# Activation and key transposes by DMA instead of TensorE in an eight-core encoder layer

**Profiler page.** How to read it: one execution, slowest core, us unless ns; L and a number is a source line. 1 busy time by engine, 2 the same in 40 slices (tenths; PEclk the granted TensorE clock), 3 DMA queues, 4 the chain that set the end, 5 groups by cost and what they waited for, 6 DMA issues and landing times.

```text
span 2245.6 us, 46021 instructions; the slowest of 8 cores (2233.1 to 2245.6 us)
## 1 busy us (share of the span) xinstructions
PE 2112.3 (94%) x17065; PEld 1149.6 (51%) x17065; DVE 1037.8 (46%) x1992; ACT 1187.2 (53%) x2217; POOL 212.8 (9%) x297
## 2 busy tenths in 40 slices
PE   3999999999899999999788789999999999999998
PEld 1565666565556656656454444444444444444444
DVE  2455555555555565564654443333333333333332
ACT  2566666665888888988687622223232322223222
POOL 2222222222101111110000000000000000000000
PEclk9999999999999999999998999999999999999999
DMA  9522222221535556452463721111112111111101
GB/s 286 137 86 81 95 95 86 82 94 65 108 75 105 108 111 123 86 101 60 93 152 95 158 73 67 47 66 47 67 47 66 48 66 48 57 56 47 61 20 58
DMA packets 104808, 192.10 MB, mean 86 GB/s; under 512 B 42945, under 2 KB 63762, under 8 KB 103698
## 3 DMA queue, kind: packets, MB, share of 16 engines
q1 hardware_dynamic: 63746, 153.49, 20.2%
q0 software_dynamic: 40848, 35.66, 11.3%
HBM read 164.28 MB, written 60.49 MB: 100 GB/s over the span
## 4 chain that ended last, share of the span: by engine, by line
PE 86%; DMA 5%; DVE 4%; issue 2%; ACT 2%; SPq 0%; POOL 0%; DVEq 0%; ACTq 0%; POOLq 0%
PE ps L990 20%; PE ps L977 20%; PE ps L755 13%; PE ps L957 10%; PE ps L1008 6%; PE ps L872 5%; PE ps L746 3%; DMA s_wst<-win 2%; ACT s_PT L1037 1%; DMA x1s<-s_xre 1%; PE ps L735 1%; PE ps L1013 1%; PE ps L906 1%; PE ps L773 1%; DVE s_accS L1488 1%
## 5 line engine op out<-in xcount | busy, mean ns | idle before, releaser
L1037 ACT ACTIVATE s_PT<-ps,s_k_btab 128x1024 bf16<-128x1024 f32 (+1 forms) x544 | 568.1, 1087 | 118.4 <-PE ps L1008 95.0
L977 PE MATMUL ps<-s_fT,s_Wup 128*128 128x512 bf16 (+1 forms) x2304 | 454.9, 359 | 15.7 <-DVE s_fT L1541 12.7
L990 PE MATMUL ps<-s_Wdn,s_upT 128*128 128x512 bf16 (+1 forms) x2112 | 460.9, 379 | 0.0
L957 PE MATMUL ps<-s_KV,s_PT 128*128 128x130 bf16 x4224 | 342.8, 224 | 19.3 <-DVE s_accS L1488 16.9
L977 PEld LDWEIGHTS ps<-s_fT,s_Wup 128*128 128x128 bf16 x2304 | 208.5, 98 | 258.2 <-issue 19.2
L755 PE MATMUL ps<-s_Win,s_hT 128*128 128x512 bf16 (+1 forms) x1320 | 322.1, 388 | 16.5 <-POOL s_Win L1606 16.5
L990 PEld LDWEIGHTS ps<-s_Wdn,s_upT 128*128 128x128 bf16 (+1 forms) x2112 | 206.4, 98 | 243.1
L1193 ACT ACTIVATE s_rst<-ps 128x512 f32<-128x512 f32 (+1 forms) x288 | 158.7, 556 | 308.2 <-PE ps L977 302.8
L957 PEld LDWEIGHTS ps<-s_KV,s_PT 128*128 128x128 bf16 x4224 | 252.9, 99 | 125.4 <-issue 120.0
L1553 DVE TENSOR_TENSOR s_upT<-s_rst 128x512 bf16<-128x512 f32 (+1 forms) x288 | 183.0, 640 | 267.1 <-ACT s_rst L1193 266.9
L1008 PE MATMUL ps<-s_qT,s_KV 64*128 64x256 bf16 (+1 forms) x2176 | 214.4, 276 | 12.1 <-ACT s_PT L1037 9.5
(11 more groups left out here) (184 smaller groups left out, 1970.2 us busy)
## 6 DMA issues: line engine op xcount, KB each, us to landing
s_xin<-xp SPq DMA_DIRECT2D x32, 512.0 KB, 3.3
s_x1r<-x1s SPq DMA_DIRECT2D x32, 512.0 KB, 4.7
s_xres<-x1s SPq DMA_DIRECT2D x32, 512.0 KB, 4.7
yp<-s_yf SPq DMA_DIRECT2D x32, 512.0 KB, 2.9
s_wst<-win SPq DMA_DIRECT2D x5, 2048.0 KB, 22.5
s_xre<-xp SPq DMA_DIRECT2D x19, 512.0 KB, 4.2
x1s<-s_xre SPq DMA_DIRECT2D x19, 512.0 KB, 3.1
kp<-s_kf SPq DMA_DIRECT2D x32, 256.0 KB, 3.1
```

What stands on the lines that cost most here:

```text
L957: ins = pe.matmul(bank[6 + qt][:, s * VW:(s + 1) * VW], lhsT=pt[:, s, q0:q0 + 128], rhs=Vat(h, 2 * m + t), start=m == 0 and t == 0 and s == 0,
L977: ins = pe.matmul(bank[b][:, 0:ntk], lhsT=Wup[:, kc, c_ * 128:(c_ + 1) * 128], rhs=fT[gp % 2][:, kc, 0:ntk], start=kc == 0, stop=kc == 7, ...
L990: ins = pe.matmul(bank[b][0:nt, :], lhsT=upT[:, c_, kk * 128:kk * 128 + nt], rhs=Wdn[c_ // 8][:, c_ % 8, n * 512:(n + 1) * 512], start=c_ ...
L1037: act.activation(out=PT[n % NPT][:, :, 0:w], in_=ps[:, 2 + 2 * sl:4 + 2 * sl, 0:w], func=AF.Exp, bias=C["btab"][:, bi:bi + 1])._wait_ge(S[ ...
```

**Timings so far.**

| what | value |
|---|---|
| time, median of 3 runs | 2245.41 us (2243.75 to 2247.09) |
| the profiled execution: its own time; span of the slowest core | 2247.16 us; 2245.6 us |
| spans of the 8 cores; mean granted TensorE clock | 2233.1 to 2245.6 us; 0.980 to 0.982 of full speed |
| busy: TensorE matmuls, ScalarE, VectorE, GpSimd | 2112.3 us (94%), 1187.2 (53%), 1037.8 (46%), 212.8 (9%) |
| chain that ended last: TensorE, DMA, VectorE, ScalarE | 86%, 5%, 4%, 2% |
| busy share of the 16 DMA engines: SyncE's queue, GpSimd's queue | 20.2%, 11.3% |
| from issue to landing: 128 KB load of `qT`, 128 KB load of `oc` from `gsc`, 512 KB load of `xin` | 3.0, 3.5, 3.3 us |

**Reference program.**

```python
def layer_forward(x, S0, past_k, past_v, start, lam_init, ...):      # D_MODEL = 1024
    h = rms(x, g_pre_mix)
    z = h @ w_in                                  # 1024 x 3088
    q_g, k_g, v_g, r_g, a_g, q_d, k_d, v_d = jnp.split(z, SPLITS, axis=-1)
    gate = log_sigmoid(a_g @ w_gate_up + b_gate) / GLA_TAU
    S_new, o_g = gla_scan(S0, qg, kg, vg, gg)     # 4 heads, gated linear attention
    o_g = rms(o_g, g_gla_out) * silu(rg)
    # 4 heads of block-causal attention (chunks of 64); sample rows also see 2048 cached keys
    o_d = diff_attend(qd, keys, vals, q_pos, k_pos, lam, slopes)   # softmax1 - lam * softmax2
    o_d = rms(o_d, g_subln) * (1.0 - lam_init)
    o = concatenate([o_g, o_d], axis=-1)          # 512 + 512 columns
    x = x + rms(o @ w_out, g_post_mix)
    f = rms(x, g_pre_ffn)
    f = square(relu(f @ w_ff_up)) @ w_ff_down     # 1024 -> 4096 -> 1024
    x = x + rms(f, g_post_ffn)
    return x, kd, vd, S_new
```

**Change tried.** Five kinds of transposes become DMA transposes issued by SyncE, straight into the SBUF tiles that the matmuls read: x rows from tile 3 on (TD), prompt keys (KD), output-projection rows (the linear-attention half from DRAM in GL, the attention half in WT), sample keys (SK, one for each unit) and MLP rows (FT). Their PSUM copies by VectorE go. GpSimd scales the prompt keys by 0.125 where VectorE's copy did. The sample units stand at fixed steps, 26 apart from step 14, instead of being merged into the W events; `FILL` is 0.28 instead of 0.32; GpSimd issues loads of MLP weight pieces only when the attention step that precedes them in the list is done, and loads the cached keys of a unit ahead of its values. The last transposes of x and of MLP rows stand earlier in the order. The diff, cut:

```diff
 def front_events():
...
+    t = lambda o: "T" if o < DT else "TD"        # DT = 3
     for i in range(NT + 1):
         j = i - 1
-        seq = [("A", i), ("XA", i + 1), ("QK", i), ("C", i), ("KV", j), ("V", i), ("U", j), ("U2", j), ("R", i), ("XB", i + 1),
-               ("F", j), ("RA", i), ("D", i), ("RB", i), ("K2", i), ("DB", i), ("O", j), ("Q2", i), ("OR", j), ("T", i + 1),
+        seq = [("A", i), ("XA", i + 1), ("QK", i), ("C", i), ("KV" if j == 0 else "KD", j), ("V", i), ("U", j), ("U2", j), ("R", i), ("XB", i + 1), (t(i + 1) if i + 1 >= DT else "", i + 1),
+               ("F", j), ("RA", i), ("D", i), ("RB", i), ("K2", i), ("DB", i), ("O", j), ("Q2", i), ("OR", j), (t(i + 1) if i + 1 < DT else "", i + 1),
                ("OB", j), ("V2", i), ("E", i)]
...
-    return [("W0", o), ("W1", o), ("W2", o), ("WB", o)]
+    return [("W1", o), ("W2", o), ("WB", o)]
...
+UNIT_STEPS = 26
+UNIT_FIRST = 14
+def sample_events():
...
     for m in range(16):
+        n = UNIT_FIRST + UNIT_STEPS * m
+        put(n, ("SK", m))
+        put(n + 6, ("SS", m))
+        put(n + 7, ("SX", m))
+        put(n + 12, ("SP", m))
...
-FILL = 0.32
-UNITS = [1, 1, 2, 1, 2, 1, 2, 2, 2, 2, 1]
+FILL = 0.28
...
+            for i_, o in enumerate(w_order[:-2]):
+                if o not in wt_step and n >= w_ready[o] and (i_ < 2 or w_order[i_ - 2] in w2_done):
+                    wt_step[o] = n
+                    tl.append(("WT", o, 0, True, 0.0))
...
+                if cur[0][0] == "W1" and cur[0][2] == 0 and (cur[0][1] not in wt_step or n < wt_step[cur[0][1]] + 4):
+                    break
...
             if k < len(tiles):
-                ev += [("DN", 2 * tiles[k]), ("DN", 2 * tiles[k] + 1)]
+                ev += [("DN", 2 * tiles[k])]
             if k < len(nxt):
                 ev += [("FT", nxt[k])]
+            if k < len(tiles):
+                ev += [("DN", 2 * tiles[k] + 1)]
...
 # TensorE
             elif kind == "A":
                 nt = ntok(o)
-                freed(pe, ("T", o))
+                transposed(pe, o)
...
-            elif kind == "W0":
...
-                for kc in range(8):
-                    ins = pe.transpose(bkb[b][:, kc, 0:nt], ocs(o)[0:nt, kc * 128:(kc + 1) * 128], ident[0:nt, 0:nt])
-                full(ins, b)
             elif kind in ("W1", "W2"):
...
-                    freed(pe, ("W0", o))
+                    if o == 0:
+                        pe.wait_ge(S["glz"], 16)
+                    else:
+                        pe.wait_ge(S["gl%d" % slot[o]], 16 * (nth[o] + 1))
+                    otd_wait(pe, o)
+                ob = 4 * (posW[o] % 2)
                 for kc in range(2 * k, 2 * k + 2):
-                    ins = pe.matmul(bank[b][0:nt, :], lhsT=oT[:, kc, 0:nt], rhs=Wout[:, kc, n * 512:(n + 1) * 512],
+                    ins = pe.matmul(bank[b][0:nt, :], lhsT=glT(o)[:, kc, :] if kc < 4 else oT[:, ob + kc - 4, 0:nt], rhs=Wout[:, kc, n * 512:(n + 1) * 512],
...
             elif kind == "UP":
...
-                    for t in tiles:
-                        freed(pe, ("FT", t))
+                    pe.wait_ge(S["ftd"], 16 * (FFN_POS[tiles[-1]] + 1))
...
 # GpSimd
+                    pool.tensor_scalar(kb[:, :], kf[o % 2][:, :], 0.125, None, ALU.mult).then_inc(S["kb"], 1)
...
             elif kind == "WU":
...
+                pool.wait_ge(S["pv"], seen)
...
 # SyncE
             elif kind == "GL":
...
-                    sp.dma_start(out=ocs(o)[:, 0:512], in_=rows(gsc, o)).then_inc(S["gl%d" % slot[o]], 16)
+                        done(sp, ("W2", TILES[4 * nth[o] - 4 + slot[o]]))
+                    sp.dma_start_transpose(out=glT(o), in_=rows(gsc, o)).then_inc(S["gl%d" % slot[o]], 16)
...
+            elif kind == "TD":
+                sp.wait_ge(S["xn"], o + 1)
+                done(sp, ("V2", o - 2))
+                sp.dma_start_transpose(out=hT[o % 2][:, :, :], in_=xn[o % 2][:, :]).then_inc(S["htd%d" % (o % 2)], 16)
+            elif kind == "KD":
...
+                sp.wait_ge(S["kb"], o + 1)
+                sp.dma_start_transpose(out=KV[:, :, (o - 1) * 128:o * 128], in_=kb[:, :]).then_inc(S["kvd"], 16)
+            elif kind == "WT":
...
+                if i >= 2:
+                    done(sp, ("W2", ord_W0[i - 2]))
+                ob = 4 * (i % 2)
+                sp.dma_start_transpose(out=oT[:, ob:ob + 4, 0:ntok(o)], in_=ocs(o)[0:ntok(o), 512:1024]).then_inc(
+                    S["otd%d" % (i % 2)], 16)
+            elif kind == "SK":
+                m = o
+                sp.wait_ge(S["ks%d" % (m % 2)], 16 * (m // 2 + 1))
+                if m >= 1:
+                    done(sp, ("SS", m - 1))
+                sp.dma_start_transpose(out=kTs[:, :, :, :].rearrange("p a h n -> p (a h) n"),
+                                       in_=ksb[m % 2][:, :, :].rearrange("p a n -> p (a n)")).then_inc(S["ktd"], 16)
+            elif kind == "FT":
...
+                sp.wait_ge(S["fxn"], i + 1)
+                sp.dma_start_transpose(out=fT[gp % 2][:, :, q * 128:q * 128 + ntok(o)],
+                                       in_=fxn[0:ntok(o), :]).then_inc(S["ftd"], 16)
```

More of the change, by code:

```diff
@@ L127 @@
 SUBS = {"W1": 4, "W2": 4, "SP": 2}
-COST = {"KV": 0.45, "U": 0.45, "F": 0.25, "O": 0.7, "W0": 0.5, "W1": 0.435, "W2": 0.435, "SK1": 0.45, "SK2": 0.45,
-        "SS": 0.5, "SP": 0.45, "SSN": 0.5, "SPN": 0.25, "FT": 0.5, "UP": 1.73, "DN": 6.9}
+COST = {"KV": 0.45, "U": 0.45, "F": 0.25, "O": 0.7, "W1": 0.435, "W2": 0.435,
+        "SS": 0.5, "SP": 0.45, "SSN": 0.5, "SPN": 0.25, "UP": 1.73, "DN": 6.9}
 def expand(events):
@@ L158 @@
 GAP_FILL = 0.45
+DT = 3
 def front_events():
     ev = [("XA", 0), ("XB", 0), ("T", 0)]
+    t = lambda o: "T" if o < DT else "TD"
     for i in range(NT + 1):
         j = i - 1
-        seq = [("A", i), ("XA", i + 1), ("QK", i), ("C", i), ("KV", j), ("V", i), ("U", j), ("U2", j), ("R", i), ("XB", i + 1),
-               ("F", j), ("RA", i), ("D", i), ("RB", i), ("K2", i), ("DB", i), ("O", j), ("Q2", i), ("OR", j), ("T", i + 1),
+        seq = [("A", i), ("XA", i + 1), ("QK", i), ("C", i), ("KV" if j == 0 else "KD", j), ("V", i), ("U", j), ("U2", j), ("R", i), ("XB", i + 1), (t(i + 1) if i + 1 >= DT else "", i + 1),
+               ("F", j), ("RA", i), ("D", i), ("RB", i), ("K2", i), ("DB", i), ("O", j), ("Q2", i), ("OR", j), (t(i + 1) if i + 1 < DT else "", i + 1),
                ("OB", j), ("V2", i), ("E", i)]
         for kind, o in seq:
-            if 0 <= o <= NT and (kind != "U2" or o == 0):
+            if kind and 0 <= o <= NT and (kind != "U2" or o == 0):
                 ev.append((kind, o))
@@ L175, in back_events, with put @@
 def back_events(o):
-    return [("W0", o), ("W1", o), ("W2", o), ("WB", o)]
-def sample_jobs():
-    jobs = []
-    for m in range(16):
[L183 to L211, removed]
+    return [("W1", o), ("W2", o), ("WB", o)]
+UNIT_STEPS = 26
+UNIT_FIRST = 14
+def sample_events():
+    ev = {}
+    def put(n, *e):
+        ev.setdefault(n, []).extend(e)
+    for m in range(16):
+        n = UNIT_FIRST + UNIT_STEPS * m
[3 more added lines that the diff above has]
+        put(n + 12, ("SP", m))
+    n = UNIT_FIRST + UNIT_STEPS * 15 + 16
+    put(n, ("SSN", 0))
+    put(n + 1, ("SXN", 0))
+    for b in range(4):
+        put(n + 4 + b, ("SPN", b))
+    put(n + 9, ("SE", 0))
+    put(n + 11, ("SR", 0))
+    return ev, n + 11
 def tile_fill(p, q):
@@ L237, in place_residual_loads @@
 def place_residual_loads(tl):
-    order = [e[1] for e in tl if e[0] == "W0"]
+    order = [e[1] for e in tl if e[0] == "WT"]
     buf, _ = residual_buffers(order)
@@ L265, in timeline @@
         tl.insert(k, ("WL", i, 0, True, 0.0))
-    k = max(i for i, e in enumerate(tl) if e[0] == "T")
+    k = max(i for i, e in enumerate(tl) if e[0] == "TD")
     tl.insert(k + 1, ("QL", 0, 0, True, 0.0))
@@ L275, in timeline @@
     back = []
-    sample = sample_jobs()
     for gi in range(NG - 1):
@@ L279, in timeline @@
         w = tile_fill(p, q)
[L280 to L283, removed]
         back.append((last_of[gi] + 9, place_rows(expand(w), p, q)))
-    assert not sample
     back.append((end0 + 20, expand(back_events(0) + [("WC", 0)])))
@@ L291, in at_step @@
         timed.setdefault(n, []).extend(expand(list(evs)))
-    for i, e in enumerate(("KV", "U", "F", "O")):
+    sample, sr = sample_events()
+    for n, ev in sample.items():
+        at_step(n, *ev)
+    at_step(sr + 10, ("GL", 0), ("SF", 0))
+    at_step(sr + 13, ("SG", 0))
+    for j in range(8):
+        at_step(sr + 6 + 7 * j, ("WU", j))
+    at_step(sr + 62, ("WU", 12))
+    at_step(sr + 69, ("WU", 13))
+    for i, e in enumerate(("KD", "U", "F", "O")):
         at_step(i, (e, NT))
@@ L308, in timeline @@
     done = 0.0
-    hold = 0
     cur = []
+    w_order = [e[1] for _, w in back for e in w if e[0] == "W1" and e[2] == 0] + TILES[-2:]
+    w_ready = {o: n0 for n0, w in back for e in w for o in [e[1]] if e[0] == "W1"}
+    wt_step = {}
+    w2_done = set()
+    pend = []
+    closed = True
```

(144 more changed lines are left out.)

19 lines of the change are left out of this document (4 added, 15 removed).

**After the run.** The edit cost 1.8% of the run time.

The changed kernel is slower: the ratio to the kernel before is 1.0177, with a 95% interval of 1.0155 to 1.0199, which is 2280 to 2290 us against 2245.41. Three of its five runs took 2337 to 2567 us, with the cores of one die at a lower granted clock; the comparison leaves them out.

What follows compares the result with a forecast made beforehand. TensorE was taken to bound the kernel wherever the change acts, with ScalarE next in attention. The sum was 2245 - 91.7 - 10 + 26, about 2170 us, with a range of 2110 to 2260.

Steps and rivals of the forecast that it cites:

- 91.7 us of TensorE transposes gone: TensorE busy time removed: x 18.7 us, prompt keys 12.9, output-projection rows 21.1, sample keys 19.5, MLP rows 19.5.
- 10 us of two waits gone: Part of TensorE's waits before the output-projection transposes (12.6 us) and the up-projection (13.3 us), counted back as 10 us.
- 26 us given back: Estimated loss of 26 us to late transposes, ScalarE (near TensorE's share in attention) and the new order.
- 40.6: Attention: 40.6 us of TensorE transposes removed, bringing TensorE near ScalarE's share, so not all was expected to come through.
- the sum's terms for MLP rows and for the two waits: MLP-row transposes, 19.5 us of TensorE busy time; waits before output-projection transposes and up-projection, 10 us counted back.
- The strongest way to the other side: Front phase: 30 late x tiles each stall TensorE 5 us, 150 in all, giving about 2293 us; slower 0.18.
- The rival that fell: Follow-up rival: new order, fixed unit steps and lower FILL cost the time; attention above 755, total above 2245 us.

**Why the prediction was wrong.**

The forecast was 2170 us, by this sum: 91.7 us of TensorE transposes gone, 10 us of two waits gone, 26 us given back. The kernel took about 2285, slower and not faster. Two terms of the sum failed.

**What late transposes, ScalarE and the new order give back: forecast 26 us, measured about 90 us for lateness alone.** This decides the outcome. In attention, three kinds of DMA transposes landed late; with these left out (and the matmuls still waiting for the rows) attention took 719.9 us against 773.5, so their lateness cost 54 us. In the front phase, leaving out the x transposes brought 547.6 us to 527.6, another 16 to 20 (other runs with the same front phase took 543.3 to 546.3 us for it). In the last stage TensorE stood 16.6 us before the last transposed rows on core 5; with zeros written in place of the MLP weight loads that wait was 1.2 us, and the stage was 20 us shorter. The prediction took the waits in attention as covered because the rows are fetched some steps ahead; it compared with plain 128 KB loads that land in 3 to 3.5 us, and only x was given a price for the bad case. In the trace, 512 KB transposes of sample keys took a median of 6.9 us and up to 25.8.

**Why they were late in attention, the main cause: the MLP weight loads run beside them, and SyncE's queue chains them behind row stores.** With zeros written in place of the weight loads, attention fell by 40 us in the changed kernel and by 7 in the kernel before; the last stage fell by 20 and by 6. With residual stores and loads moved 3 and 6 steps later in SyncE's order, and all loads kept, attention fell by 19. With both edits, in one run, it took 716.9 us, as little as with the transposes left out. The weight loads had been there before, nearly off the critical path; the change put transfers that TensorE waits for beside them. That the two compete for the DMA engines is the likely reason, but the edit took away GpSimd's issuing as well, and no run separates these. Which part of the weight loads does most of it, the up- or the down-projection's, was not tried.

Two effects follow from the stalls. TensorE's granted clock in attention fell from a mean of 0.96 to 0.92 of full speed on core 5: the stage ran for 133 us at 1.2 GHz instead of 2.4, against 65 us with the transposes left out. It fell during each of the eight longest waits of the stage; around one of them, for transposed sample keys (11.9 us, from 919.9 us on), the means were

```profile
850.00:900.00 50.00, 44.23 (x539) 25.72 (x540) 24.73 (x52) 41.47 (x53) 3.53 (x5) 1.00 0.49 91
900.00:950.00 50.00, 35.80 (x430) 22.16 (x426) 19.74 (x43) 33.66 (x38) 7.57 (x11) 0.83 0.99 123
```

with the clock, as a share of full speed, third from the end of the line. TensorE's busy time was 660.6 us against 644.8 with the transposes left out, for the same 7584 matmuls: 16 us of that core's loss. And ScalarE waited 19 us before the first MLP group's rows, with the exponentials behind them.

**What leaves TensorE: counted 91.7 us, worth about 54.** The prediction added up the busy time of the transposes' groups. Matmuls overlap, and those groups overlap their neighbours, so the sum counts more than the engine's stream gets shorter: in the trace before, transposes of one group last 219 ns and start 56 ns apart. With the x transposes left out and TensorE otherwise saturated, 368 fewer transposes (240 of x, 128 of keys) shortened the front phase by 17.4 us (545.0 to 527.6): 47 ns each, where the busy time per instruction was 78 to 101 ns and the mean duration 219 to 230. By that, all 1,152 transposes were worth about 54 us (65 by the 56 ns), and the 536 that fall in attention about 25, where the prediction took 40.6. The Trainium skill ("TensorE: Matmul & The Clock Gate", Part 4: PE-mode transpose) gives about 275 ns for a transpose in one kernel's context. The mean durations here, 219 to 230 ns, are near that, and the cost in a full stream was a sixth of it.

**What was right.** TensorE bounds the front phase and the MLP. The last stage did get shorter, by 20 us, where the sum's terms for MLP rows and for the two waits make nearly 30: its 248 transposes make 11.7 at 47 ns, and the 12.7 us of waits for VectorE's copies went nearly to nothing, but the wait for the last row load (11.4 us), of which the prediction counted a part as saved, gave way to the 16.6 us for the last transposed rows. The strongest way to the other side was also named rightly in kind (transposes that take long or wait behind others in the queue) but placed in the front phase, at 5 us a tile. There the wait was 0.7 us for each of the 23 late tiles on core 5 (15.2 us), about enough to cancel the gain; the loss came in attention.

**The rival that fell.** The new order with its lower fill rate is not what cost the time: with that order kept and the transposes left out, attention was 9 us shorter than before. It did give up a part of the 25 us: TensorE still waited 33 us for exponentials, against 9.5 before. How much of that is the order and how much ScalarE's share of the stage was not separated.

**What to carry to other kernels.**

A transfer that replaces an engine's work enters the queue and the DMA engines that are already in use: price it by what else is moving in that stage and by every wait that stands ahead of it in its queue, not by the landing time of another kind of transfer with nothing beside it. Loads that were nearly harmless off the critical path become part of it when such a transfer is put beside them. And price removed matmuls by what their stage loses in length, not by the busy time of their group: here 47 ns instead of 80.

**What the runs showed of the hardware.**

A DMA transpose keeps the DMA engines busy far longer than a plain transfer of its size. In the front phase, 28 transposes of 256 KB (x rows) make the difference between a busy share of 0.54 in 446.5 us and of 0.32 in 428.8 us of all 16 engines: 104 us, or 3.7 us each, about 71 GB/s. One landed a median of 5.7 us after its issue. SyncE's plain transfers in the kernel before moved 153.49 MB in 20.2% of 2245.6 us, 338 GB/s. The Trainium skill ("Advanced Engine Details and Errata", X-Bar Transpose (TRN2)) has transposes as fast as regular DMAs, at 350 to 400 GB/s. The traces here do not agree for these shapes: 71 against 338 GB/s. The transposes also come in more packets: SyncE's queue went from 63,746 to 211,154 for 33 MB more.

Issuing a transpose can also hold SyncE itself: a median of 1.2 us for 128 or 256 KB and of 3.6 us for 512 KB, and up to 16.8 us for 512 KB while other traffic was in flight. A plain issue took 0.3 us.
